# Two weight tiles in step: the first two tiles of ten dense stages multiplied contraction tile by contraction tile

### What does this kernel compute?

```python
def swiglu(x, w1, w3, w2):
    return (jax.nn.silu(x @ w1) * (x @ w3)) @ w2

def layer_norm(x, g, b):
    xf = x.astype(jnp.float32)
    mu = jnp.mean(xf, -1, keepdims=True)
    var = jnp.mean(jnp.square(xf - mu), -1, keepdims=True)
    return ((xf - mu) * lax.rsqrt(var + LN_EPS) * g + b).astype(x.dtype)
...
        h = h + (g_ssm * y_ssm + g_lru * y_lru) @ w_out[l]
        hn = rmsnorm(h, norm2_w[l])
        gate, up = jnp.split(hn @ w_ffn_in[l], 2, axis=-1)
        h = h + (jax.nn.silu(gate) * up) @ w_ffn_out[l]
```

### What does the change do?

A new helper takes two weight tiles at once: for each contraction tile it waits for the input once and issues three matmuls into the first output bank and three into the second. All ten stages call it for weight tiles 0 and 1; the remaining tiles run as before. Both tiles' buffers are released at the end of the last contraction tile.

```diff
+    def products_pair(self, pe, out0, out1, xh, xl, nk, ready):
+
+        c = self.core
+        pe.wait_ge(self["lo_done"], 2)
+        for k in range(nk):
+            w = slice(k * P, (k + 1) * P)
+            pe.wait_ge(ready, k + 1)
+            for h, out in enumerate((out0, out1)):
+                pe.matmul(out, c.whi[:, h, w], xh[:, k], start=k == 0, stop=False)
+                pe.matmul(out, c.whi[:, h, w], xl[:, k], start=False, stop=False)
+                mm = pe.matmul(out, c.wlo[:, h, w], xh[:, k], start=False, stop=k == nk - 1)
+                if k == nk - 1:
+                    mm.then_inc(self["slot_used"], 1)
...
-                up(0)
+                pe.wait_ge(ph["bank_free"], 1)
+                ph.products_pair(pe, c.ps[:, 0], c.ps[:, 1], c.xh, c.xl, DT, ph["xl_done"])
+                up(0, first=2)
...
-                four(0)
+                pe.wait_ge(ph["bank_free"], 2)
+                ph.products_pair(pe, c.ps[:, 0], c.ps[:, 1], c.xh, c.xl, DT, ph["xl_done"])
+                four(0, first=2)
...
-                for t in range(DT):
-                    if t >= 2:
-                        pe.wait_ge(ph["res_done"], t - 1)
-                    ph.products(pe, t // 4, t % 4, c.ps[:, 4 + t % 2], c.xh, c.xl, 0, DT, True, True, ready=ph["yl_done"] if t == 0 else None)
+                ph.products_pair(pe, c.ps[:, 4], c.ps[:, 5], c.xh, c.xl, DT, ph["yl_done"])
+                for t in range(2, DT):
+                    pe.wait_ge(ph["res_done"], t - 1)
+                    ph.products(pe, t // 4, t % 4, c.ps[:, 4 + t % 2], c.xh, c.xl, 0, DT, True, True)
```

### What does the profiler show before the change?

The page is one execution under the profiler, slowest core; times in us unless marked ns, Lnnn a source line. Parts: engine busy times, 40 slices in busy tenths (PEclk is TensorE's granted clock), DMA queues, the critical chain, the costliest instruction groups (busy, mean ns, idle before and its releaser), DMA issues. The chain is left out here.

```text
span 3995.3 us, 44743 instructions
## 1 busy us (share of the span) xinstructions
PE 3604.5 (90%) x16162; PEld 2815.3 (70%) x16200; DVE 1782.0 (45%) x2970; ACT 1451.4 (36%) x2379; POOL 48.8 (1%) x44
## 2 busy tenths in 40 slices
PE   7999989988999899988998899958888897889998
PEld 6877657766888688866677687836676675667876
DVE  3333458435332433344864433265655446534333
ACT  4322425353332433242545332244544335323322
POOL 0000020000000000001000000000000000000000
PEclk9999998688999899999898999979999998999999
DMA  3332210002332123221001233211121122222331
GB/s 134 95 106 72 99 44 1 1 27 69 96 105 88 64 94 101 88 88 60 1 1 37 70 99 102 82 33 44 53 64 59 58 79 66 73 70 90 94 104 59
DMA packets 73728, 276.78 MB, mean 69 GB/s; under 512 B 10368, under 2 KB 11904, under 8 KB 72832
## 3 DMA queue, kind: packets, MB, share of 16 engines
q1 hardware_dynamic: 73600, 275.12, 21.1%
HBM read 272.99 MB, written 2.10 MB: 69 GB/s over the span
## 5 line engine op out<-in xcount | busy, mean ns | idle before, releaser
L341 PE MATMUL ps<-xh,whi 128*128 128x512 f32 x2880 | 1151.1, 400 | 166.4 <-DVE xl L482 70.2
L342 PE MATMUL ps<-xl,whi 128*128 128x512 f32 x2880 | 1135.2, 394 | 0.0
L343 PE MATMUL ps<-xh,wlo 128*128 128x512 f32 x2880 | 1134.0, 394 | 0.0
L313 DVE TENSOR_TENSOR wlo<-raw,whi 128x1024 fp32r<-128x1024 f32 (+2 forms) x464 | 602.4, 1298 | 1075.4 <-ACT whi L309 1075.4
L341 PEld LDWEIGHTS ps<-xh,whi 128*128 128x128 f32 x2880 | 549.4, 191 | 311.7 <-issue 142.1
L309 ACT ACTIVATE whi<-raw 128x1024 fp32r<-128x1024 f32 (+2 forms) x464 | 514.7, 1110 | 509.4 <-PE ps L343 501.4
L343 PEld LDWEIGHTS ps<-xh,wlo 128*128 128x128 f32 x2880 | 549.6, 191 | 117.7
L342 PEld LDWEIGHTS ps<-xl,whi 128*128 128x128 f32 x2880 | 550.9, 191 | 112.6 <-issue 2.4
L341 PE MATMUL ps<-ffn_hh,whi 128*128 128x512 f32 x880 | 350.6, 398 | 12.6 <-DVEq L607 12.6
L343 PE MATMUL ps<-ffn_hh,wlo 128*128 128x512 f32 x880 | 349.8, 397 | 0.0
L342 PE MATMUL ps<-ffn_hl,whi 128*128 128x512 f32 x880 | 349.7, 397 | 0.0
(11 more groups left out here) (327 smaller groups left out, 3940.0 us busy)
## 6 DMA issues: line engine op xcount, KB each, us to landing
raw<-in_ffn_up SPq DMA_DIRECT2D x216, 512.0 KB, 3.5
raw<-in_ffn_down SPq DMA_DIRECT2D x80, 704.0 KB, 4.0
raw<-in_mix_in SPq DMA_DIRECT2D x40, 512.0 KB, 3.5
raw<-in_ssm_in SPq DMA_DIRECT2D x40, 512.0 KB, 3.6
raw<-in_lru_in SPq DMA_DIRECT2D x20, 512.0 KB, 3.5
raw<-in_mix_out SPq DMA_DIRECT2D x16, 512.0 KB, 3.2
raw<-in_ssm_out SPq DMA_DIRECT2D x12, 512.0 KB, 3.7
raw<-in_lru_out SPq DMA_DIRECT2D x8, 640.0 KB, 3.9
```

Of the source, the lines that this page charges most:

```text
L313: dve.tensor_tensor(self.core.wlo[:, u % HALF, 0:width], self.core.raw[:, u, 0:width], self.core.whi[:, u % HALF, 0:width].bitcast(F32), A ...
L341: pe.matmul(out, c.whi[:, h, w], xh[:, k0 + k], start=first and k == 0, stop=False)
L342: pe.matmul(out, c.whi[:, h, w], xl[:, k0 + k], start=False, stop=False)
L343: mm = pe.matmul(out, c.wlo[:, h, w], xh[:, k0 + k], start=False, stop=last and k == nk - 1)
```

### What were the times without the change?

| What | Value |
|---|---|
| Time, median of 3 runs | 3993.78 us (3992.47 to 4023.08) |
| Span of the profiled execution | 3995.3 us |
| TensorE matmuls busy | 3604.5 us, 90% of the span |
| VectorE busy | 1782.0 us, 45% |
| ScalarE busy | 1451.4 us, 36% |
| TensorE idle until an input tile of a layer normalisation (L341 after VectorE's `xl`, L482) | 70.2 us, 22 times, the longest 22.3 |
| ScalarE's first evacuation of a pair in the feed-forward (L563) | mean 597 ns |

### What was expected?

TensorE was taken to bound these stages. Losses of 13 us in seven stages and 13.5 us in three were summed to +27 us; the forecast was 4019 us, between 4005 and 4029, with 0.93 for within 1%.

### Faster or slower?

Run time went up by 0.83%.

Over 20 runs each, the kernel with the change takes 4014.76 us (median) and the kernel before 3993.12 us: 21.6 us more. The ratio is 1.0083, with a 95% interval of 1.0053 to 1.0112. This ratio leaves out two runs of the kernel before that lie over 1.5% above its fastest, and none of the change; the quotient of the two medians above, from all runs, is 1.0054, so the loss is less sure in its size (0.5 to 1.1%) than in its sign.

A forecast was written before the change was run, and what follows sets the result against it.

The forecast's parts named there:

- The seven stages behind a normalisation gain a little and lose a little more: Five feed-forwards, two projections: 2.7 us gained, 3.1 us stand; with half speed, about 1.9 us lost each, 13 together.
- Half speed follows each stand and costs 1.5 us: In all ten stages, TensorE runs at half speed after standing ahead of weight tile 2, costing 1.5 us more.
- The mixer outputs and the branch output gain nothing and lose 4.5 us each: Three stages whose input tiles come nearly fast enough: 3.0 us gap plus 1.5 us half speed, 13.5 us together.
- The way to no loss, with the split of tile 2 hidden after all: Strongest way to end not slower: seven stages gain 19 us, against some 9 us of gaps in three; 3984 us.
- The sum, 27 us: Over the ten stages: 13 us lost in the seven and 13.5 us in the other three.

### Why was the prediction right, and which term was mis-sized?

The main cause of the slowdown is that two weight tiles multiplied in step release both buffers only at their end, so the split of the third tile, which ran behind the second tile before, now runs with TensorE standing: 2.30 to 2.33 us in each of the ten stages. The two halves of the change were separated on the chip. With tile 1 five contraction tiles behind tile 0, so that tile 0 was released 18 matmuls before the pair's end, the ten waits were gone and the ten stages took 6.9 us less than before. With the old order and only the release put off, the ten waits were there and the stages took 34.2 us more. The order of the matmuls itself cost nothing: within the pair they stood 0.227 us apart at full clock, as before. The change itself took 18.3 us more in these stages, and 21.6 us by the medians (4014.76 against 3993.12 us).

- *The seven stages behind a normalisation gain a little and lose a little more: right.* The forecast for one stage was a gain of 2.7 us from filled waits against a stand of 3.1 us. Both were smaller. In the first feed-forward the pair ended at 35.96 against 37.45 us for tile 1 before, 1.5 us earlier, and TensorE then stood 2.30 us; over the seven stages the gain was 0.9 to 2.5 us. The gain was smaller mainly because the start was slow for longer: 12 matmuls at half rate in the first feed-forward and 7 to 13 over the seven stages, where seven had been allowed for. The stand was shorter because tile 0 is released three matmuls, 0.68 us, ahead of the pair's end. So two errors offset each other, and the net stayed near the forecast 0.4 us: 0.08 to 1.08 us in the six stages where the clock did not fall.
- *Half speed follows each stand and costs 1.5 us: the mis-sized term.* It had been read from one gap of 2.54 us and put on all ten stages. It followed four of the ten stands: the three residual stages and one feed-forward. With the old order and the late release, feed-forwards that had it lost 1.6 us more than those without (4.2 against 2.5 to 2.6), so its size was right and its count was not. The seven stages lost 5.8 us together, not 13. The trace of the kernel before would have warned of it: of its five gaps of 2.51 to 2.54 us at the place that was read, one was followed by full speed (granted clock 1.00). What decides it stays open.
- *The mixer outputs and the branch output gain nothing and lose 4.5 us each: right.* They lost 4.1 to 4.2 us each, 12.5 together against 13.5 forecast, and with the old loop put back there alone they were within 0.1 us of their old times. The pair there ended 0.1 to 0.3 us earlier in the mixer outputs and no earlier in the branch output; the stand was 2.33 us, where 3.0 had been put.
- *The way to no loss, with the split of tile 2 hidden after all:* it did not happen in the change. With tile 1 five contraction tiles behind, the split was hidden, so it can be had by releasing tile 0 early, but the seven stages gained only 0.65 to 0.86 us each, not 2.7.

The sum, 27 us, was more than the 18.3 us counted in the ten stages; put on the 3994 us of the kernel before it gives 4021 us, not the 4019 us that was forecast. The 3 us between that count and the medians are not placed: one attention stage, which the change does not touch, is 25 to 28 us longer when some 60 us of it run at half clock, and the unaltered stages outside the attentions took 2 to 4 us more than before in the two kernels whose attentions were both long, and 11 to 14 us more in the two whose attentions were both short. So the mechanism was right, and that 4019 us came within 5 us of 4014.76 us is in part luck.

### What carries over to other kernels?

Before two tiles are multiplied in step, look at what the first tile's early end releases. With two buffers, tile 1's matmuls are the time in which tile 2 is prepared, and filling small waits in tile 0 by taking that cover away gives one long wait for several short ones. Let the second tile trail far enough that the first is released in time for the preparation; five of eight steps did it here, the only distance tried, and a gain of the whole kernel was not shown. Expect little where the inputs come about as fast as they are used: the three residual stages gained 0.3 to 0.5 us each that way.

### What did the runs show of the hardware that was not expected?

Waits of the same length, 2.30 to 2.33 us, were followed by half speed in 4 of 10 cases in the change, 6 of 10 with the old order and late release, and 0 of 7 with the pair in seven stages; the granted clock was 0.50 to 0.54 behind the one kind and 1.00 behind the other. Of the 25 gaps of 2.51 to 2.54 us ahead of the second dense parts, in the five kernels traced, 18 were followed by half speed (granted clock 0.50 to 0.63) and 7 by full speed (1.00). After standing for 22 us TensorE began the first feed-forward at half rate, 0.43 us from start to start instead of 0.227: for 12 matmuls in the change, 10 with the pair in seven stages, whose first feed-forward has the same code, and 8 with tile 1 five contraction tiles behind. The granted clock of the profile reads 1.00 in that stretch of the change (22.25 to 28.00 us), so there it does not show the half rate. The Trainium skill, "TensorE: Matmul & The Clock Gate", Part 1: The HAM clock gate, says that the number of slow matmuls at a start differs between runs of one kernel. The trace agrees with 12 and 10 at the same start, though of two kernels. The attention of a layer runs some 60 us at a granted clock of 0.51 to 0.56 in some executions and at 1.00 in others, at the same place in the code (205 to 207 against 179 to 181 us); what sets it was not tried.
